# Turning the differential attention's probabilities by DMA instead of by TensorE, in the second mixers of a two-block network

## The chip, the cores and the metric

The kernel runs on one core of a Trainium2 chip. The metric is the device time of one execution in microseconds, as the median of several runs. TensorE is called PE, its weight loads PEld, VectorE DVE, ScalarE ACT, GpSimd POOL, and SyncE, which here only issues DMAs, SP.

## The reference

Sequence length is 256, width 1024. Two blocks of a first kind (a mixer of four branches and a dense SwiGLU) are followed by two of a second kind: a mixer of four branches and a feed-forward block, dense in the first and with eight experts in the second. One branch of the second mixer is differential attention: 4 heads with values of width 64, and for each head two sets of queries and keys of width 32. With causal mask and relative bias,

```python
p1 = softmax(q1 @ k1.T * 32 ** -0.5 + bias)      # 256 x 256, causal
p2 = softmax(q2 @ k2.T * 32 ** -0.5 + bias)
o  = (p1 - lam * p2) @ v                         # then a norm per head
```

For the product with the values, PE contracts over the partitions, so the probabilities must stand with the keys on the partitions. The scores come out with the queries on the partitions, so each head's difference p1 - lam * p2 has to be turned: three 128x128 blocks (the upper right one is zero by the mask).

## The kernel before, in words

All matrices stream from memory as chunks of 1 MB (128 x 2048 float32) through a ring of 6 (`raw`). ACT rounds a chunk to `w_hi`, DVE forms the rest `w_lo` in place (L2006), and PE multiplies three times per block (hi by hi, lo by hi, hi by lo: L869 to L871). One chunk is one *position* of a mixer, called a gemm half in what follows: 24 matmuls. `fetch` on SP waits until PE has freed a ring slot, so SP runs five chunks ahead of PE.

The order of the work around the stream is written out by hand. Behind the gemm half of a position PE runs `attend2(k, pos)`, DVE and ACT run `work2(k, pos)`. In front of its own `work2` each of DVE and ACT converts the chunk that PE needs two positions later. The table `G2` says which PSUM banks a position claims, `UP_AT` behind which positions a chunk of branch weights is multiplied (`branch_pair`, L1221 to L1223: behind 14, 18, 22 and 24).

The differential attention of a second mixer works on two pairs of heads. Position 12 (17 for the second pair) computes the scores; DVE and ACT do the softmax and DVE writes p1 - lam * p2 into `P2m` (L2394, L2398), which it signals per head by `dif_p`. Position 14 (19) turns the blocks on PE (`transposes_to`, L851), and DVE (L2404) and ACT copy them back from PSUM into `P2m`. Position 15 (20) multiplies with the values (`values_across`, L949), position 16 (21) turns the result.

Other operands are turned by DMA already, by a helper pair on POOL. `split_halves` (L2851) copies 256 float32 columns as two planes of 16 bit words into one of two `planes` buffers; SP then issues a transposing DMA (L810) into `planes_t`; `join_halves` (L2858) puts the words together again and counts `gturn_ready`. `plane()` numbers these blocks. The table `TURNED2` gives the position at which SP, in its stream of weight fetches, waits for a block's split (`planes_out`) and issues its DMA. In a second mixer these blocks are `aq`, `ak`, `at`, `cx`, `cb`; POOL does them in `mix2`, in that order, and goes on to `merge` (sums of the branches, L2969).

Of the kernel before, what the change touches and what calls it, by code (L numbers as in the profile page):

```python
# [16 lines left out]
P = 128  # L17
# [13 lines left out]
FB = 256  # L31
# [172 lines left out]
def expert_stream(v):  # L204
# [15 lines left out]
}  # L220
G2 = {
    5: [(f"as{h}", [h]) for h in range(4)],
    8: [("pl", [0])], 9: [(("yT", 2), [2])], 10: [("dqk", [0, 1])], 11: [(("yT", 0), [2])], 12: [(f"ds{i}", [i]) for i in range(4)], 14: [("dt0", [0]), ("dt1", [1])], 15: [("do0", [2])], 16: [("dy0", [2])],
    17: [(f"ds{i + 4}", [i]) for i in range(4)], 19: [("dt2", [0]), ("dt3", [1])], 20: [("do1", [2])], 21: [("dy1", [2])], 23: [(("yT", 3), [3])],
}


TURNED1 = (("gt", 8, 6), ("rt", 13, 4), ("xs", 17, 4), ("y1", 19, 2), ("y2", 23, 2))
UP_AT = {14: 0, 18: 1, 22: 2, 24: 3}
Y_AT = {9: 2, 11: 0, 15: 1, 23: 3}  # L230
TURNED2 = (("aq", 2, 2), ("ak", 3, 2), ("at", 7, 6), ("cx", 10, 2), ("cb", 11, 2))


def y_turn(k, i):
# [11 lines left out]
def program(nc, a, out, stop=99):  # L246

    ctx = ExitStack()
    with ctx:
# [246 lines left out]
        def at(name, l, n=1):  # L496

            return l * STEPS[name] + n
# [347 lines left out]
        def _(pe):  # L846
# [287 lines left out]
            def attend2(k, pos):  # L1134
                l = k[1]
                if pos == 5:
                    pe.wait_ge(T["kq2_lo"], at("kq2_lo", l, 2))
                    strip_scores(k, [f"as{h}" for h in range(4)], 64, lambda h: h // 2)
                elif pos == 11:
                    pe.wait_ge(free[X[2]], use((k, "yT", 0), X[2]))  # L1140
                    pe.wait_ge(gturn_ready, turned_no(k, "at", 5))
                    values_across((k, "yT", 0), X[2], lambda h: P2m[:, h, :], U2["va"])
                elif pos == 8:
                    gemm_waits(k, 3)
                    if l == 0:
                        pe.wait_ge(par2_loaded, 16 * NPAR2)
                    b = X[0]
                    pe.wait_ge(free[b], use((k, "pl"), b))
                    for pair in range(2):
                        for t, cols, w in ((0, slice(pair * S, pair * S + S), slice(0, S)),  # L1150
                                           (1, slice(pair * S + P, pair * S + S), slice(S, S + P))):
                            for g in (2 * pair, 2 * pair + 1):
                                last = mm(bank[b][strip(g), cols], u[:, t, U2["pc"] + g * 64:U2["pc"] + g * 64 + 64], poolw[:, g, w],
                                          start=t == 0, stop=t == 1)
                    last.then_inc(full[b], 1)
                elif pos == 9:
                    b, key = X[2], (k, "yT", 2)
                    pe.wait_ge(free[X[0]], ev((k, "pl"), X[0]))
                    pe.wait_ge(free[b], use(key, b))
                    for pair in range(2):  # L1160
                        for g in (2 * pair, 2 * pair + 1):
                            last = mm(bank[b][strip(g), pair * S:pair * S + S], wgrp[strip(g), l, pair, :], plT[strip(g), pair, :],
                                      start=True, stop=True)
                    last.then_inc(full[b], 1)
                elif pos == 10:
                    gemm_waits(k, 4)
                    for i, o in ((0, U2["qd"]), (1, U2["kd"])):
                        transposes_to((k, "dqk"), X[i], [u[:, t, o + p * P:o + p * P + P] for p in range(2) for t in range(NT)])
                elif pos in (12, 17):
                    r = 0 if pos == 12 else 1  # L1170
                    for i in range(2):
                        pe.wait_ge(free[X[i]], ev((k, "dqk"), X[i]))
                    strip_scores(k, [f"ds{4 * r + i}" for i in range(4)], 32, lambda i: r)
                elif pos in (14, 19):
                    r = 0 if pos == 14 else 1
                    for i in range(2):
                        pe.wait_ge(T["dif_p"], at("dif_p", l, 2 * r + i + 1))
                        transposes_to((k, f"dt{2 * r + i}"), X[i], [P2m[:, 2 * i, j * P:j * P + P] for j in range(3)])
                elif pos in (15, 20):
                    r = 0 if pos == 15 else 1  # L1180
                    b = X[2]
                    pe.wait_ge(free[b], use((k, f"do{r}"), b))
                    for i in range(2):
                        pe.wait_ge(free[X[i]], ev((k, f"dt{2 * r + i}"), X[i]))
                    values_across((k, f"do{r}"), b, lambda h: P2m[:, 2 * h, :], U2["vd"] + 128 * r, 1)
                elif pos in (16, 21):
                    b, key = X[2], (k, f"dy{0 if pos == 16 else 1}")
                    pe.wait_ge(free[b], use(key, b))
                    for t in range(NT):
                        last = tr(bank[b][:, t * S:t * S + P], oT2[:, t * P:t * P + P])  # L1190
                    last.then_inc(full[b], 1)
# [326 lines left out]
        def _(act):  # L1518
# [246 lines left out]
            def work2(k, pos):  # L1765
                l = k[1]
                if pos % 2 == 1:
                    gemm_out(k, pos // 2)
                if pos == 4:
                    for i, name, scale in ((2, "aq", 0.125), (0, "ak", 1.0)):  # L1770
                        act.wait_ge(gturn_ready, turned_no(k, name, 1))
                        go(kq2[:, i], aturn[:, i // 2], ACT.Copy, scale=scale).then_inc(T["kq2_hi"], 1)
                elif pos == 10:
                    key = (k, "dqk")
                    for i, scale in ((0, 1.0), (2, 32 ** -0.5)):
                        b = X[1 if i == 0 else 0]
                        wait_full(key, b)
                        go(kq2[:, i].rearrange("p a b -> p (a b)"), bank[b][:, :], ACT.Copy, scale=scale).then_inc(T["kq2_hi"], 1)
                elif pos == 5:
                    for h in range(4):  # L1780
                        softmax_exp((k, f"as{h}"), X[h], h, P2m[:, h, :], T["moba_exp"])
                elif pos == 8:
                    wait_full((k, "pl"), X[0])
                    evac(0, X[0], plT[:, :, :].rearrange("p a b -> p (a b)"), bank[X[0]][:, :])
                elif pos in (12, 17):
                    r = 0 if pos == 12 else 1
                    for i in range(4):
                        softmax_exp((k, f"ds{4 * r + i}"), X[i], i, P2m[:, i, :], T["dif_exp"])
                elif pos in (14, 19):
                    r = 0 if pos == 14 else 1  # L1790
                    i = 1
                    wait_full((k, f"dt{2 * r + i}"), X[i])
                    evac(0, X[i], P2m[:, 2 * i, :], bank[X[i]][:, 0:384])
                elif pos in (15, 20):
                    wait_full((k, f"do{0 if pos == 15 else 1}"), X[2])
                    evac(0, X[2], oT2[:, :], bank[X[2]][:, 0:S])
                elif pos == 21:
                    act.wait_ge(T["d_ss"], at("d_ss", l))
                    rsqrt(small[:, 48:56], small[:, 48:56], HD, eps2, T["d_rstd"])
# [146 lines left out]
            n = 0  # L1946
# [44 lines left out]
        def _(dve):  # L1991
# [345 lines left out]
            def work2(k, pos):  # L2337
# [40 lines left out]
                elif pos in (12, 17):  # L2378
# [12 lines left out]
                    for i in range(2):  # L2391
# [3 lines left out]
                        link(last)  # L2395
                        for t, s in ((0, slice(0, P)), (1, slice(P, 3 * P))):
                            cc = 40 + 4 * t + 2 * i
                            last = V.scalar_tensor_tensor(out=P2m[:, 2 * i, s], in0=P2m[:, 2 * i, s], scalar=small[:, cc:cc + 1],  # L2398
                                                          in1=P2m[:, 2 * i + 1, s], op0=ALU.mult, op1=ALU.add)
                        last.then_inc(T["dif_p"], 1)  # L2400
                elif pos in (14, 19):
                    r = 0 if pos == 14 else 1
                    wait_full((k, f"dt{2 * r}"), X[0])
                    V.tensor_copy(P2m[:, 0, :], bank[X[0]][:, 0:384]).then_inc(free[X[0]], 1)  # L2404
                elif pos in (16, 21):
                    r = 0 if pos == 16 else 1
                    b, key = X[2], (k, f"dy{r}")
# [423 lines left out]
        def _(pool):  # L2831
# [101 lines left out]
            def mix2(k):  # L2933
# [17 lines left out]
                for i, (name, o) in enumerate((("cx", U2["cb"]), ("cb", U2["bb"]))):  # L2951
                    for t in range(NT):
                        split_halves((k, name, t), u[:, t, o:o + 256])
                    for t in range(NT):
                        join_halves((k, name, t), cturn[:, i, :, t * P:t * P + P])

            def merge(k):
                l, first = k[1], k[0] == "mix1"
# [155 lines left out]
```

## Time and profile before

| | |
|---|---|
| median of 3 runs | 2463.44 us (2463.38 to 2463.61) |
| profiled execution | 2463.62 us |
| its span | 2462.0 us |
| PE busy | 2443.0 us (99%) |
| DVE, ACT, POOL busy | 1825.6, 1525.6, 369.9 us |
| granted TensorE clock | 0.999 of full |
| transposing DMAs | 124, 3.2 us to landing (median) |

The span runs from the first to the last recorded instruction; the execution's own time is 1.62 us longer. The two second mixers lie at about 903 to 1090 and 1290 to 1475 us of the span.

### The profile page before, as it was taken

The numbers are of one execution on the slowest core, as the hardware profiler recorded it, in microseconds if no ns is written. First come the engines' busy times: TensorE is split into PE (matmuls) and PEld (weight loads), VectorE is DVE, ScalarE is ACT, GpSimd is POOL, SyncE is SP. The second block draws the span as 40 slices with busy tenths as digits, with TensorE's granted clock in tenths as the row PEclk, the third lists the DMA queues.
The fourth block names the chain that finished last, engine by engine and source line by source line (L and its number), as shares of the span: only waits on it lengthen the run. The fifth ranks groups of instructions, "written<-read, shape, count | busy, mean of one in ns | idle before, by whom it ended". The sixth has DMA issues, their size and how long they took to land.

```text
span 2462.0 us, 31798 instructions
## 1 busy us (share of the span) xinstructions
PE 2443.0 (99%) x11518; PEld 1998.5 (81%) x11518; DVE 1825.6 (74%) x1841; ACT 1525.6 (62%) x1587; POOL 369.9 (15%) x383
## 2 busy tenths in 40 slices
PE   8999999999999999999999999999999999999998
PEld 7888888888888887888888887888888888888887
DVE  6788655668765555665555768988889889988998
ACT  6665544656554455555445556777777777777776
POOL 0522111043022123112104113000000000000011
PEclk9999999999999999999999999999999999999999
DMA  6565566556556676556656557999999999999996
GB/s 259 182 187 172 185 216 205 173 172 191 172 177 215 210 216 197 184 172 208 216 188 203 180 183 303 375 378 378 387 373 386 375 386 373 385 370 391 366 401 270
DMA packets 158429, 650.02 MB, mean 264 GB/s; under 512 B 77950, under 2 KB 78326, under 8 KB 83585
## 3 DMA queue, kind: packets, MB, share of 16 engines
q1 hardware_dynamic: 153328, 632.90, 72.2%
q0 software_dynamic: 4720, 15.57, 1.7%
q8 instruction: 58, 0.95, 0.2%
q10 hardware_dynamic: 288, 0.33, 0.0%
q14 instruction: 35, 0.28, 0.0%
HBM read 625.00 MB, written 7.48 MB: 257 GB/s over the span
## 4 chain that ended last, share of the span: by engine, by line
PE 99%; DMA 0%; ACT 0%; issue 0%; DVE 0%; ACTq 0%; SPq 0%; DVEq 0%
PE bank L869 14%; PE bank L871 13%; PE bank L870 13%; PE bank L1437 8%; PE bank L1435 8%; PE bank L1436 8%; PE bank L1408 4%; PE bank L1410 4%; PE bank L1409 4%; PE bank L884 4%; PE bank L886 4%; PE bank L885 4%; PE bank L851 3%; PE bank L949 1%; PE bank L1251 1%; PE bank L1253 1%
## 5 line engine op out<-in xcount | busy, mean ns | idle before, releaser
L2006 DVE TENSOR_TENSOR w_lo<-raw,w_hi 128x2048 fp32r<-128x2048 f32 x583 | 1346.3, 2311 | 416.5 <-ACT w_hi L1528 402.6
L1528 ACT ACTIVATE w_hi<-raw 128x2048 fp32r<-128x2048 f32 (+1 forms) x588 | 1119.9, 1906 | 320.2 <-PE bank L886 117.3
L869 PE MATMUL bank<-w_hi,xhi 128*128 128x512 f32 x1456 | 576.8, 396 | 1.1 <-issue 0.4
L870 PE MATMUL bank<-w_hi,xlo 128*128 128x512 f32 x1456 | 567.6, 390 | 0.0
L871 PE MATMUL bank<-w_lo,xhi 128*128 128x512 f32 x1456 | 567.5, 390 | 0.0
L1435 PE MATMUL bank<-w_hi,xhi 128*128 128x512 f32 x896 | 358.5, 400 | 0.7 <-issue 0.7
L1437 PE MATMUL bank<-w_lo,xhi 128*128 128x512 f32 x896 | 350.0, 391 | 0.0
L1436 PE MATMUL bank<-w_hi,xlo 128*128 128x512 f32 x896 | 349.5, 390 | 0.0
L869 PEld LDWEIGHTS bank<-w_hi,xhi 128*128 128x128 f32 x1456 | 273.5, 188 | 66.9 <-issue 7.0
L871 PEld LDWEIGHTS bank<-w_lo,xhi 128*128 128x128 f32 x1456 | 273.5, 188 | 58.1
L870 PEld LDWEIGHTS bank<-w_hi,xlo 128*128 128x128 f32 x1456 | 273.8, 188 | 54.3
L1437 PEld LDWEIGHTS bank<-w_lo,xhi 128*128 128x128 f32 x896 | 168.2, 188 | 35.5
L1435 PEld LDWEIGHTS bank<-w_hi,xhi 128*128 128x128 f32 x896 | 168.3, 188 | 32.8 <-issue 1.1
L1436 PEld LDWEIGHTS bank<-w_hi,xlo 128*128 128x128 f32 x896 | 168.6, 188 | 31.5
L1408 PE MATMUL bank<-w_hi,ghi 128*128 128x512 f32 x448 | 175.2, 391 | 0.1
L1410 PE MATMUL bank<-w_lo,ghi 128*128 128x512 f32 x448 | 174.4, 389 | 0.0
L1409 PE MATMUL bank<-w_hi,glo 128*128 128x512 f32 x448 | 174.3, 389 | 0.0
L3008 POOL DMA_DIRECT2D expert_rows<-y x7 | 4.1, 584 | 742.9 <-ACT y L1528 742.9
L1528 ACT ACTIVATE ghi<-bank 128x256 fp32r<-128x256 f32 x118 | 45.0, 384 | 108.6 <-PE bank L851 108.6
L884 PE MATMUL bank<-w_hi,ghi 128*128 128x512 f32 x264 | 103.5, 392 | 0.0
L886 PE MATMUL bank<-w_lo,ghi 128*128 128x512 f32 x264 | 102.8, 389 | 0.0
L885 PE MATMUL bank<-w_hi,glo 128*128 128x512 f32 x264 | 102.7, 389 | 0.0
(398 smaller groups left out, 2550.5 us busy)
## 6 DMA issues: line engine op xcount, KB each, us to landing
raw<-in_wexpert SPq DMA_DIRECT2D x336, 1024.0 KB, 5.1
raw<-in_wdense SPq DMA_DIRECT2D x248, 1024.0 KB, 4.9
expert_rows<-y POOLq DMA_DIRECT2D x7, 512.0 KB, 4.7
planes_t<-planes SPq DMA_TRANSPOSE x124, 3.2
expert_rows<-back POOLq DMA_DIRECT2D x3, 512.0 KB, 4.2
x<-in_x SPq DMA_DIRECT2D x2, 512.0 KB, 5.0
raw<-in_wdense SPq DMA_DIRECT2D x4, 256.0 KB, 6.2
biasT<-bias_rows POOLq DMA_DIRECT2D x1, 1024.0 KB, 6.7
```

The costliest lines, as they stand in the source:

```text
L869: mm(bank[banks[t]][:, :], xhi[:, k0 + k, tok], wh, start=start and k == 0, stop=False)
L870: mm(bank[banks[t]][:, :], xlo[:, k0 + k, tok], wh, start=False, stop=False)
L871: last = mm(bank[banks[t]][:, :], xhi[:, k0 + k, tok], wl, start=False, stop=stop and k == 3)
L884: mm(b, xh, hi[:, h, o:o + 512], start=first and k == 0, stop=False)
L1408: mm(dst, ghi[:, m, j % 2, :], hi[:, h, w], start=first, stop=False)
L1409: mm(dst, glo[:, m, j % 2, :], hi[:, h, w], start=False, stop=False)
L1410: return mm(dst, ghi[:, m, j % 2, :], lo[:, s, w], start=False, stop=final)
L1435: mm(bank[b][:, :], xhi[:, kt, 0:P], hi[:, h, w], start=kt == 0, stop=False)
L1436: mm(bank[b][:, :], xlo[:, kt, 0:P], hi[:, h, w], start=False, stop=False)
L1437: last = mm(bank[b][:, :], xhi[:, kt, 0:P], lo[:, s, w], start=False, stop=kt == KT - 1)
L1528: return nc.scalar.activation(dst, src, f, **kw)
L2006: V.tensor_tensor(lo[:, c % RAW, :], raw[:, c % RAW, :], hi[:, c % HI, :].bitcast(F32), ALU.subtract).then_inc(lo_ready, 1)
```

## The change

The PE transposes of positions 14 and 19, their PSUM banks and the copies back are removed. The difference of a pair's second head is written to `P2m[:, 1]` instead of `P2m[:, 2]`, so that a pair fills 768 columns in a row. These are three blocks of 256 columns, which POOL splits and joins in place and SP turns: `dt0` at positions 13 and 14, `dt1` at 17 and 18. PE waits for the third block's join in front of the product with the values.

```diff
-    8: [("pl", [0])], 9: [(("yT", 2), [2])], 10: [("dqk", [0, 1])], 11: [(("yT", 0), [2])], 12: [(f"ds{i}", [i]) for i in range(4)], 14: [("dt0", [0]), ("dt1", [1])], 15: [("do0", [2])], 16: [("dy0", [2])],
-    17: [(f"ds{i + 4}", [i]) for i in range(4)], 19: [("dt2", [0]), ("dt3", [1])], 20: [("do1", [2])], 21: [("dy1", [2])], 23: [(("yT", 3), [3])],
+    8: [("pl", [0])], 9: [(("yT", 2), [2])], 10: [("dqk", [0, 1])], 11: [(("yT", 0), [2])], 12: [(f"ds{i}", [i]) for i in range(4)], 15: [("do0", [2])], 16: [("dy0", [2])],
+    17: [(f"ds{i + 4}", [i]) for i in range(4)], 20: [("do1", [2])], 21: [("dy1", [2])], 23: [(("yT", 3), [3])],
-TURNED2 = (("aq", 2, 2), ("ak", 3, 2), ("at", 7, 6), ("cx", 10, 2), ("cb", 11, 2))
+TURNED2 = (("aq", 2, 2), ("ak", 3, 2), ("at", 7, 6), ("cx", 10, 2), ("cb", 11, 2), ("dt0", 13, 3), ("dt1", 17, 3))
...
-                elif pos in (14, 19):
-                    r = 0 if pos == 14 else 1
-                    for i in range(2):
-                        pe.wait_ge(T["dif_p"], at("dif_p", l, 2 * r + i + 1))
-                        transposes_to((k, f"dt{2 * r + i}"), X[i], [P2m[:, 2 * i, j * P:j * P + P] for j in range(3)])
...
-                    for i in range(2):
-                        pe.wait_ge(free[X[i]], ev((k, f"dt{2 * r + i}"), X[i]))
-                    values_across((k, f"do{r}"), b, lambda h: P2m[:, 2 * h, :], U2["vd"] + 128 * r, 1)
+                    pe.wait_ge(gturn_ready, turned_no(k, f"dt{r}", 2))
+                    values_across((k, f"do{r}"), b, lambda h: P2m[:, h, :], U2["vd"] + 128 * r, 1)
...
-                    evac(0, X[i], P2m[:, 2 * i, :], bank[X[i]][:, 0:384])
...
-                            last = V.scalar_tensor_tensor(out=P2m[:, 2 * i, s], in0=P2m[:, 2 * i, s], scalar=small[:, cc:cc + 1],
+                            last = V.scalar_tensor_tensor(out=P2m[:, i, s], in0=P2m[:, 2 * i, s], scalar=small[:, cc:cc + 1],
...
-                    V.tensor_copy(P2m[:, 0, :], bank[X[0]][:, 0:384]).then_inc(free[X[0]], 1)
...
+                for r in range(2):
+                    for i in range(3):
+                        if i < 2:
+                            pool.wait_ge(T["dif_p"], at("dif_p", l, 2 * r + i + 1))
+                            split_halves((k, f"dt{r}", i), rows[:, i * FB:i * FB + FB])
+                        else:
+                            join_halves((k, f"dt{r}", 0), rows[:, 0:FB].rearrange("p (m n) -> p m n", m=2))
+                            split_halves((k, f"dt{r}", i), rows[:, i * FB:i * FB + FB])
+                    for i in (1, 2):
+                        join_halves((k, f"dt{r}", i), rows[:, i * FB:i * FB + FB].rearrange("p (m n) -> p m n", m=2))
```

On PE, at position 14 of the first second mixer, the rows before are these (`ident_t` is the identity; the rows behind the transposes are the branch product):

```order
L871 MATMUL bank<-w_lo,xhi 128x512
L851 MATMUL bank<-ident_t,P2m 128x128 [waits bank_free4,dif_p]
L851 MATMUL bank<-ident_t,P2m 128x128 x2
L851 MATMUL bank<-ident_t,P2m 128x128 [waits bank_free5,dif_p]
L851 MATMUL bank<-ident_t,P2m 128x128 x2
L1221 MATMUL bank<-w_hi,xhi 128x512 [waits bank_free2,bank_free3,bank_free6,lo_ready]
```

In the changed kernel the branch product follows the gemm half directly, and the product with the values at position 15 waits for the counter of the joins (`gated_turned` is the semaphore behind `gturn_ready`):

```order
L871 MATMUL bank<-w_lo,xhi 128x512
L949 MATMUL bank<-P2m,u 64x256 [waits gated_turned,bank_free6]
L949 MATMUL bank<-P2m,u 64x256
L949 MATMUL bank<-P2m,u 64x128 x2
L869 MATMUL bank<-w_hi,xhi 128x512 [waits lo_ready,bank_free3,bank_free2]
```

The wait on the two banks of the turned blocks is gone there, and that on the last join has come in its place.

On SP, the stream of fetches behind the last `cb` transposes of that mixer was one run of 24 chunks, and now has six transposing DMAs in it:

```order
 L810 DMA_TRANSPOSE planes_t<-planes_128 128x4x128 x2
-L796 DMA raw<-in_wdense 128x2048 x24
+L796 DMA raw<-in_wdense 128x2048 x2
+L810 DMA_TRANSPOSE planes_t<-planes_128 128x4x128 x2
+L796 DMA raw<-in_wdense 128x2048 x2
+L810 DMA_TRANSPOSE planes_t<-planes_128 128x4x128
+L796 DMA raw<-in_wdense 128x2048 x3
+L810 DMA_TRANSPOSE planes_t<-planes_128 128x4x128 x2
+L796 DMA raw<-in_wdense 128x2048 x2
+L810 DMA_TRANSPOSE planes_t<-planes_128 128x4x128
+L796 DMA raw<-in_wdense 128x2048 x15
```

Each of these DMAs waits for its split, and the fetches behind it wait with it.

## Rows read from the trace of the kernel before

**Rows 1.** The page: busy time, the chain that ended last, one group, one DMA issue.

```profile
PE 2443.0 (99%) x11518; PEld 1998.5 (81%) x11518; DVE 1825.6 (74%) x1841; ACT 1525.6 (62%) x1587; POOL 369.9 (15%) x383
...
PE 99%; DMA 0%; ACT 0%; issue 0%; DVE 0%; ACTq 0%; SPq 0%; DVEq 0%
...
L1528 ACT ACTIVATE w_hi<-raw 128x2048 fp32r<-128x2048 f32 (+1 forms) x588 | 1119.9, 1906 | 320.2 <-PE bank L886 117.3
...
raw<-in_wdense SPq DMA_DIRECT2D x248, 1024.0 KB, 4.9
```

**Rows 2.** Timeline of PE, first turn: start us, us, engine, line, what [idle before].

```profile
987.58 0.39 PE L871 MATMUL bank<-w_lo,xhi 128*128 128x512 f32 x1
987.81 0.81 PE L851 MATMUL bank<-ident_t,P2m 128*128 128x128 f32 x6
...
988.93 0.39 PE L1223 MATMUL bank<-w_lo,xhi 128*128 128x512 f32 x1
```

**Rows 3.** Timeline of PE, position 18, where nothing stands between gemm and branch.

```profile
1017.90 0.39 PE L871 MATMUL bank<-w_lo,xhi 128*128 128x512 f32 x1
1018.13 0.39 PE L1221 MATMUL bank<-w_hi,y_hi 128*128 128x512 f32 x1
...
1023.34 0.39 PE L1223 MATMUL bank<-w_lo,y_hi 128*128 128x512 f32 x1
```

**Rows 4.** Groups by line and shape, PE: busy us, mean ns | idle before.

```profile
L851 PE MATMUL bank<-ident_t,P2m 128*128 128x128 f32 x24 | 3.3, 272 | 0.0
```

**Rows 5.** Timeline of DVE, attention turn and both pairs of heads.

```profile
943.41 2.28 DVE L2006 TENSOR_TENSOR w_lo<-raw,w_hi 128x2048 fp32r<-128x2048 f32 x1
...
982.66 0.75 DVE L2398 SCALAR_TENSOR_TENSOR P2m<-P2m,small 128x128 f32<-128x128 f32 x2
...
983.90 0.75 DVE L2398 SCALAR_TENSOR_TENSOR P2m<-P2m,small 128x128 f32<-128x128 f32 x2
984.57 2.28 DVE L2006 TENSOR_TENSOR w_lo<-raw,w_hi 128x2048 fp32r<-128x2048 f32 x1
...
1018.43 0.75 DVE L2398 SCALAR_TENSOR_TENSOR P2m<-P2m,small 128x128 f32<-128x128 f32 x2
...
1020.33 4.49 DVE L2006 TENSOR_TENSOR w_lo<-raw,w_hi 128x2048 fp32r<-128x2048 f32 x2
```

**Rows 6.** Timeline of PE, the two products with the values, first second mixer.

```profile
999.45 0.87 PE L949 MATMUL bank<-P2m,u 128*64 128x256 f32 x8
...
1035.22 0.87 PE L949 MATMUL bank<-P2m,u 128*64 128x256 f32 x8
```

**Rows 7.** Timeline of POOL, first second mixer.

```profile
940.85 0.61 POOL L2851 COPY planes<-P2m 128x512 uint16<-128x512 uint16 x1 [15.15 <-DVE P2m L2105]
...
944.17 2.67 POOL L2858 COPY P2m<-planes_t 128x512 uint16<-128x512 uint16 x2 [1.89 <-DMA planes_t<-planes]
...
974.69 1.17 POOL L2858 COPY cturn<-planes_t 128x512 uint16<-128x512 uint16 x1 [3.79 <-DMA planes_t<-planes]
...
1025.57 7.10 POOL L2969 TENSOR_TENSOR u<-u,gates 128x512 f32<-128x512 f32 x4 [48.17 <-DVE gates L2454]
1053.31 7.09 POOL L2969 TENSOR_TENSOR u<-u,gates 128x512 f32<-128x512 f32 x4 [20.64 <-DVE gates L2454]
```

**Rows 8.** Timeline of SP's DMA issues, first second mixer.

```profile
968.89 0.33 SPq L796 DMA_DIRECT2D raw<-in_wdense  x1
970.37 2.56 SPq L810 DMA_TRANSPOSE planes_t<-planes  x2
```

**Rows 9.** Instructions on the tile P2m, POOL: ns shortest/median/longest, first and last start.

```profile
L2851 POOL COPY planes<-P2m x12: 609/613/2672, 940.8 to 1342.9; 128x512 uint16<-128x512 uint16 x12
L2858 POOL COPY P2m<-planes_t x12: 660/1364/2634, 944.2 to 1346.8; 128x512 uint16<-128x512 uint16 x12
```

**Rows 10.** Instructions on the tile planes: the transposing DMAs, issue and landing.

```profile
L810 SPq DMA_TRANSPOSE planes_t<-planes x124: 1190/1209/2229, 66.0 to 1359.3; - x124
...
DMA to landing us min/median/max: 2.4/3.2/7.2
```

More of the change, by code:

```diff
@@ L1788, in work2 @@
                         softmax_exp((k, f"ds{4 * r + i}"), X[i], i, P2m[:, i, :], T["dif_exp"])
[L1789 to L1792, printed above, removed]
-                    evac(0, X[i], P2m[:, 2 * i, :], bank[X[i]][:, 0:384])
                 elif pos in (15, 20):
@@ L2397, in work2 @@
                             cc = 40 + 4 * t + 2 * i
-                            last = V.scalar_tensor_tensor(out=P2m[:, 2 * i, s], in0=P2m[:, 2 * i, s], scalar=small[:, cc:cc + 1],
+                            last = V.scalar_tensor_tensor(out=P2m[:, i, s], in0=P2m[:, 2 * i, s], scalar=small[:, cc:cc + 1],
                                                           in1=P2m[:, 2 * i + 1, s], op0=ALU.mult, op1=ALU.add)
                         last.then_inc(T["dif_p"], 1)
-                elif pos in (14, 19):
-                    r = 0 if pos == 14 else 1
-                    wait_full((k, f"dt{2 * r}"), X[0])
-                    V.tensor_copy(P2m[:, 0, :], bank[X[0]][:, 0:384]).then_inc(free[X[0]], 1)
                 elif pos in (16, 21):
```

## The prediction

> **What bounds the kernel now.** I read the page first. TensorE (PE) is busy for 2443.0 of 2462.0 us, and the chain that ended last is 99% PE [rows 1]. The list of waits, asked for PE alone over both second mixers, is empty: there PE never stops for another engine. So the change can only gain what its removed instructions take from PE, and only lose where its new wait stops PE. Next I read PE's timeline at the turns, then the stretch from the softmax to the product with the values on DVE, POOL and SP, to see how much time the new route has.
>
> **What is removed.** Four times (two mixers, two pairs of heads) PE turns six 128x128 blocks: 24 transposes, 3.3 us busy [rows 4]. Busy time is not the price, since PE overlaps its instructions. The price is how far the next matmuls are pushed back. Where gemm and branch product follow with nothing between, 24 steps go from 1017.90 to 1023.34, 0.227 us each, and the boundary itself costs nothing extra (1017.90 to 1018.13) [rows 3]. At the first turn the third matmul behind it (L1223) starts at 988.93; three steps after the last L871 at 987.58 it would start at 988.26 [rows 2]. One turn therefore costs 0.67 us, four cost 2.7 us. Bounds: 4 x 0.81 = 3.25 us if all of a turn's busy time [rows 2] came back; 24 x 0.272 = 6.5 us if each transpose counted alone [rows 4]. I take 2.7, since it is read from the starts of the neighbours. The evacuations of the turned banks (a DVE copy and an ACT copy at each turn) go too; neither engine sets the end, so they count as nothing.
>
> **What is added.** Per pair of heads: three splits on POOL (L2851), three transposing DMAs on SP's queue, three joins on POOL (L2858), and PE's wait for the last join in front of the value product. None of this is on PE, and POOL is idle there: after the last cturn join it waits until 1025.57 [rows 7]. The question is whether the last join is ready when PE arrives. A split or a join takes 0.61 to 2.67 us and a transposing DMA lands 2.4 to 7.2 us after its issue [rows 9, 10]. What makes a copy long is visible at the attention turn of the first half: a pair of joins starts at 944.17, while DVE's w_lo runs from 943.41 to 945.69, and takes 2.67 instead of 2 x 0.67 us [rows 5, 7]: POOL stands until the w_lo ends, and a copy then takes some 0.6.
>
> First pair. The probabilities of the first head are ready at 982.66 + 0.75 = 983.41, of the second at 983.90 + 0.75 = 984.65 [rows 5]. Split 0 ends about 984.0; its DMA lands some 2.7 us later, as at the attention turn (split at 940.85 for 0.61, join at 944.17) [rows 7], at 986.7. Split 1 meets the w_lo of 984.57 to 986.85 [rows 5] and ends about 987.45. Join 0 follows to 988.1, split 2 to 988.7. SP meanwhile issues DMA 1 (1.2 us each [rows 10]) until 988.7, then the weight fetch that has stood behind it, then DMA 2. That last one queues behind a 1 MB fetch. The nearest case: fetch issued at 968.89, transposes from 970.37 [rows 8], join at 974.69 [rows 7], so 5.8 us from the fetch's issue. That gives 988.7 + 5.8 = 994.5, and the last join ends at 995.2, or 997.1 at its longest. PE reaches the product at 999.45 now [rows 6], without the turn at 998.78. Margin 3.6 us, or 1.7.
>
> Second pair. Ready at 1018.43 + 0.75 = 1019.18 [rows 5], the second head 1.24 later as in the first pair, at 1020.42. Here two w_lo follow each other, 1020.33 to 1024.82 [rows 5]. If split 1 gets in between them it ends at 1023.2, join 0 at 1025.4, split 2 at 1026.0; SP issues DMA 1 until 1024.45, then the fetch, and DMA 2 lands at 1024.45 + 5.8 = 1030.3; the last join ends at 1030.9 to 1032.9. PE arrives at 1035.22 [rows 6], less the turn in between, 1034.55 (the turn of the first pair moves both ends alike). Margin 1.7 to 3.6 us. If split 1 has to wait for both w_lo: 1025.4, fetch at 1026.65, landing at 1032.45, join 1033.1 to 1035.1, at worst 0.5 us late. No copy of the run shows that (the longest is 2.67 us), so I take the first.
>
> So all of it hides behind two gemm halves, a branch product and the value product's own gemm half, and the added work costs nothing on PE.
>
> **What stands behind the new waits.** On SP, weight fetches. At the second pair SP stands at its place in the stream (a fetch freed when the gemm half of position 16 ends) from about 1005.7 (one product, 0.8 us, and one gemm half, 24 x 0.227, behind 999.45 [rows 6]) until split 0, and the fetch for the slot freed after position 17 leaves at 1024.45. It lands 4.9 us later and is converted by ACT and DVE in 1.9 + 2.3 us [rows 1, 5]: ready at about 1033.6. PE takes that chunk one gemm half after the product at 1035.22, 0.8 + 24 x 0.227 us later, at 1041.5. Some 8 us remain, so no weight is late; the later fetches catch up two at a time. On POOL the merging sums (L2969, 7.10 us from 1025.57 [rows 7]) come behind the last join, some 6 to 7 us later; the next of them start only at 1053.31, and PE needs none of these before the end of the mixer. On PE the value product waits alone.
>
> **The sum.** The profiled execution took 2463.62 us, of which 1.62 lie outside the span; 2463.62 - 2.7 = 2460.9. The median is 0.18 below that execution: 2463.44 - 2.7 = 2460.8. That is 0.11% less. I call a change within 0.2% (4.9 us) no change.
>
> **The rivals.**
> 1. *Part of the gain is waited back.* One copy too many meets a w_lo, above all at the second pair, where two w_lo follow each other: late by 0.5 to 1 us in each mixer, or by 0.7 at all four. The sum is 2.7 - 1 to 2.7 - 2.8: 2461.8 to 2463.5. For it: margins of 1.7 us are less than one 2.67 us copy. Against: each margin already holds the w_lo that lies in the way.
> 2. *The last join is late at all four places, and the kernel slower.* Every copy behind split 0 waits out a w_lo (2.67, joins 2.63) and DMA 2 takes the longest landing [rows 9, 10]: 984.65 + 2.67 + 2.63 + 2.67 = 992.6, + 7.2 + 2.63 = 1002.5, which is 3.7 us after 998.78. Four times, less the gain: 14.8 - 2.7 = +12.1, 2475.6. It decides from 0.67 us of lateness per place (slower at all), and from 1.9 us each (over 0.2%). Against: three copies in a row all held, and the 7.2 together, are the extremes of 24 copies and 124 transposes. The Trainium skill speaks against the change here: "VectorE: DVE Perf Modes" (Rules for kernel authors) advises TensorE for a 128x128 transpose when PSUM will do as the target, and gives 390 ns there against 1309 ns by DMA (The three transpose paths). By that page alone the change would be a loss. The trace's own pair, 0.67 us for six blocks on PE against 3.2 us median landing for one DMA [rows 2, 10], agrees with its order, but it counts only where PE waits for the landing. And "Trainium Architecture — The Big Picture" (What this means for kernel authors) calls the port shared by DVE and GpSimd an exclusive lock; the pair of joins at 944.17 agrees, and this is what would feed this rival.
> 3. *More than the neighbours' starts show.* All 24 transposes count fully: 2463.4 - 6.5 = 2456.9. Against it is [rows 2].
> 4. *Nothing but noise, because PE's weights come late.* Excluded above by some 8 us; counted into rival 2.
>
> **How the numbers follow.** Forecast 0.68, rival 1 0.24, rival 2 (with 4) 0.05, rival 3 0.03. Forecast and rival 1 lie within 0.2%: same 0.92, faster 0.03, slower 0.05. The time is that of the forecast, 2460.8. The range runs from 2460.0 (the 3.25 us bound, a little noise below it) to 2463.5, the upper end of rival 1; below and above it lie rivals 2 and 3 and a little of rival 1.
>
> **What would show it.** Right: PE's line has no L851 from P2m, the matmul behind positions 14 and 19 starts 0.23 us after the gemm's last, the value products show no idle time before them, the last join of each pair ends before PE's last gemm matmul, and the span falls by 2.7 us. POOL's copies from and to P2m rise from 24 to 48, SP's transposes from 124 to 136. Wrong: idle PE time in front of the product's matmuls with the join or the DMA as its releaser (rivals 1 and 2), or in front of a gemm with DVE's w_lo as releaser (late weights); a last DMA that lands more than 7 us behind its issue; splits that wait for two w_lo.

## The result, and the profile after

The changed kernel takes 2467.49 us (median of 22 runs) against 2463.55 for the kernel before: 1.0016 times as long, with an interval of [1.001, 1.0022]. It is 3.9 us slower: 0.16%, inside the 0.2% that the prediction called no change, but by this many runs a loss. The forecast was 2.7 us faster, and the range ended at 2463.5. One run of the changed kernel took 8338.94 us, and no trace of it is kept; the other 21 lie between 2466.99 and 2468.09. The span of the profiled execution is 2466.4 us (2462.0 before) and the mean granted clock is 0.999 in both.

The page of the changed kernel: busy time and the chain that ended last.

```profile
PE 2441.7 (99%) x11494; PEld 1996.6 (81%) x11494; DVE 1828.2 (74%) x1837; ACT 1524.9 (62%) x1583; POOL 401.1 (16%) x407
...
PE 96%; POOL 1%; issue 1%; DVE 1%; DMA 1%; ACT 1%; SPq 0%; ACTq 0%; DVEq 0%; POOLq 0%
```

PE lost its 24 instructions, POOL gained 24 and 31 us, SP has 136 transposes instead of 124. What is new against [rows 1] is the second line: POOL, DVE and DMA now have a share of the chain. PE waits for them, and its waits name the places (us in total, times, longest):

```profile
PE bank L949 <- POOL P2m L2843: 4.7, 4, 1.7
PE bank L869 <- DVE w_lo L1995: 1.8, 2, 0.9
```

L949 is the product with the values, which stops at all four places for the last join. L869 begins a gemm half, and one gemm half in each mixer stops for its `w_lo`; that wait is not for the turned blocks. PE's timeline in the first second mixer, with the idle time in brackets:

```profile
987.57 0.39 PE L871 MATMUL bank<-w_lo,xhi 128*128 128x512 f32 x1
987.80 0.39 PE L1215 MATMUL bank<-w_hi,xhi 128*128 128x512 f32 x1
...
988.25 0.39 PE L1217 MATMUL bank<-w_lo,xhi 128*128 128x512 f32 x1
...
993.01 0.39 PE L1217 MATMUL bank<-w_lo,xhi 128*128 128x512 f32 x1
...
994.31 0.50 PE L869 MATMUL bank<-w_hi,xhi 128*128 128x512 f32 x1 [0.91 <-DVE w_lo L1995]
...
999.67 0.39 PE L871 MATMUL bank<-w_lo,xhi 128*128 128x512 f32 x1
1001.72 0.87 PE L949 MATMUL bank<-P2m,u 128*64 128x256 f32 x8 [1.66 <-POOL P2m L2843]
...
1036.46 0.39 PE L871 MATMUL bank<-w_lo,xhi 128*128 128x512 f32 x1
1037.51 0.87 PE L949 MATMUL bank<-P2m,u 128*64 128x256 f32 x8 [0.67 <-POOL P2m L2843]
```

The first three lines answer to [rows 2]: the branch product now follows the gemm half 0.23 us later, and its third matmul starts at 988.25 instead of 988.93. The 0.67 us of the turn came back, as read. All of it is lost again within 14 us, and more: 0.91 in front of the gemm half at 994.31 and 1.66 in front of the product.

**Where the product's wait comes from.** SP's DMA issues behind the second transposing DMA of each pair (start, time from the first to the end of the last, count):

```profile
988.95 0.59 SPq L796 DMA_DIRECT2D raw<-in_wdense  x1
993.43 0.33 SPq L796 DMA_DIRECT2D raw<-in_wdense  x1
993.80 1.20 SPq L810 DMA_TRANSPOSE planes_t<-planes  x1
...
1026.95 1.06 SPq L796 DMA_DIRECT2D raw<-in_wdense  x2
1028.95 1.60 SPq L810 DMA_TRANSPOSE planes_t<-planes  x1
```

and POOL's copies at the same places:

```profile
985.07 2.61 POOL L2836 COPY planes<-P2m 128x512 uint16<-128x512 uint16 x1 [0.99 <-DVE P2m L2387]
988.11 0.67 POOL L2843 COPY P2m<-planes_t 128x512 uint16<-128x512 uint16 x1 [0.42 <-DMA planes_t<-planes]
988.72 0.81 POOL L2836 COPY planes<-P2m 128x512 uint16<-128x512 uint16 x1
990.25 0.67 POOL L2843 COPY P2m<-planes_t 128x512 uint16<-128x512 uint16 x1 [0.71 <-DMA planes_t<-planes]
999.29 2.28 POOL L2843 COPY P2m<-planes_t 128x512 uint16<-128x512 uint16 x1 [8.37 <-DMA planes_t<-planes]
...
1025.64 2.73 POOL L2843 COPY P2m<-planes_t 128x512 uint16<-128x512 uint16 x1
1028.32 0.61 POOL L2836 COPY planes<-P2m 128x512 uint16<-128x512 uint16 x1
...
1036.11 1.25 POOL L2843 COPY P2m<-planes_t 128x512 uint16<-128x512 uint16 x1 [6.58 <-DMA planes_t<-planes]
```

The third split is finished at 988.72 + 0.81 = 989.53. Its DMA leaves at 993.80, 4.3 us later. Between the second and the third DMA SP has two fetches, and the second (993.43) may leave only when PE has freed a ring slot, at the end of the branch product (993.01 + 0.39). The DMA then lands at 999.29, 5.9 us behind that fetch, and the last join meets a `w_lo` of DVE (998.76 to 1001.05, below) and takes 2.28 us. A join of 0.67 us would have ended at 999.96, ahead of the end of PE's last gemm matmul (999.67 + 0.39 = 1000.06): the wait took the late landing and the `w_lo` together.

The second pair is late in another way. Both fetches could leave at once, and the third DMA left as soon as its split was done (1028.32 + 0.61 = 1028.93), so no slot held it up. It landed at 1036.11, 7.2 us behind its issue. The join again met a `w_lo` (1034.55 to 1036.84) and took 1.25 us; PE's last gemm matmul ended at 1036.46 + 0.39 = 1036.85.

**Where the w_lo's wait comes from.** DVE's timeline of the changed kernel:

```profile
988.12 3.07 DVE L2360 SCALAR_TENSOR_TENSOR ybT<-cturn,par,ybT 128x255 f32<-128x255 f32 x4
...
991.97 2.29 DVE L1995 TENSOR_TENSOR w_lo<-raw,w_hi 128x2048 fp32r<-128x2048 f32 x1
...
998.76 2.29 DVE L1995 TENSOR_TENSOR w_lo<-raw,w_hi 128x2048 fp32r<-128x2048 f32 x1
...
1034.55 2.29 DVE L1995 TENSOR_TENSOR w_lo<-raw,w_hi 128x2048 fp32r<-128x2048 f32 x1 [2.12 <-ACT w_hi L1522]
```

and the same work in the kernel before, with the start of the gemm half on PE that uses this `w_lo`:

```profile
987.41 1.79 DVE L2371 SCALAR_TENSOR_TENSOR ybT<-cturn,par,ybT 128x255 f32<-128x255 f32 x4
...
989.97 2.29 DVE L2006 TENSOR_TENSOR w_lo<-raw,w_hi 128x2048 fp32r<-128x2048 f32 x1
...
993.92 0.39 PE L869 MATMUL bank<-w_hi,xhi 128*128 128x512 f32 x1
```

These four operations belong to the convolution branch (DVE's block `pos == 13`). While POOL copies (988.11 to 990.92) they take 3.07 us instead of 1.79. Two shorter groups ahead of them grew by some 0.36 us each under the first two splits (0.54 to 0.91 at 983.32, 0.61 to 0.96 at 987.12). So the `w_lo` behind them starts 2.00 us later and ends at 994.26, and PE, whose branch product ends at 993.40, waits for it.

**The balance.** Turns gone -2.7, product waits +4.7, `w_lo` waits +1.8: +3.8 us. The medians differ by +3.9, but the spans of the two profiled executions, from which the waits are read, by +4.4. The rest is that a stop costs a little more than its recorded idle time; the first matmul behind the one at 994.31, for instance, took 0.50 us instead of 0.39. The starts show the whole: the first product begins 14.15 us behind the gemm matmul at 987.57, against 11.87 (999.45 behind 987.58) before, and the second 35.79 us behind the first, against 35.77 [rows 2, 6]. That is +2.3 us in the first mixer.

### The profile page after: what moved, and what is told of

It reads as the page before. It is cut to its first block, busy times and chain, and to the rows that moved or that the text cites. A ratio compares the mean times of both kernels' runs of the same rounds, so it can differ in the third digit from the quotient of the medians.

```text
span 2466.4 us, 31770 instructions
## 1 busy us (share of the span) xinstructions
PE 2441.7 (99%) x11494; PEld 1996.6 (81%) x11494; DVE 1828.2 (74%) x1837; ACT 1524.9 (62%) x1583; POOL 401.1 (16%) x407
## 4 chain that ended last, share of the span: by engine, by line
PE 96%; POOL 1%; issue 1%; DVE 1%; DMA 1%; ACT 1%; SPq 0%; ACTq 0%; DVEq 0%; POOLq 0%
PE bank L869 13%; PE bank L870 13%; PE bank L871 13%; PE bank L1429 8%; PE bank L1431 8%; PE bank L1430 8%; PE bank L1402 4%; PE bank L1404 4%; PE bank L1403 4%; PE bank L884 4%; PE bank L885 4%; PE bank L886 4%; PE bank L851 3%; PE bank L949 1%; PE bank L1247 1%
## 5 line engine op out<-in xcount | busy, mean ns | idle before, releaser
L869 PE MATMUL bank<-w_hi,xhi 128*128 128x512 f32 x1456 | 576.8, 396 | 2.5 <-DVE w_lo L1995 1.8
L869 PEld LDWEIGHTS bank<-w_hi,xhi 128*128 128x128 f32 x1456 | 273.6, 188 | 69.4 <-issue 7.5
L1403 PE MATMUL bank<-w_hi,glo 128*128 128x512 f32 x448 | 174.3, 389 | 0.0
L2836 POOL COPY planes<-gprod 128x512 uint16<-128x512 uint16 x60 | 41.3, 717 | 385.7 <-DVE gprod L2527 385.7
```

What stands on the lines that cost most here:

```text
L869: mm(bank[banks[t]][:, :], xhi[:, k0 + k, tok], wh, start=start and k == 0, stop=False)
L1403: mm(dst, glo[:, m, j % 2, :], hi[:, h, w], start=False, stop=False)
```

## The experiments

Two claims had to be tested. The first, called A where an expectation names it, is that the product waits come from the place of the third DMA on SP, behind two fetches of which one waits for a slot. Its rival, called B, is the one that the prediction priced: the copies on POOL that wait out DVE's `w_lo`. The second claim, called C, is that the `w_lo` waits come from POOL's copies beside the convolution block on DVE.

### The third DMA behind the second

```diff
-    plane((k, name, i), c + pos_step(k, pos + i // NT + RAW - 1))
+    plane((k, name, i), c + pos_step(k, pos + (0 if name[0] == "d" else i // NT) + RAW - 1))
```

All three DMAs of a pair are issued one behind the other, in front of the fetches.

> The third transposing DMA of each pair takes the place of the first two in SP's stream, with no weight fetch between them. Theory A (its place behind two weight fetches is what makes the last join late): the waits of the value products (4.7 us in the changed kernel's profile, 1.66 at the first and 0.67 at the second pair of each mixer) go, the 0.9 us waits for DVE's w_lo stay: 2467.5 - 4.7 = 2462.8 us. Theory B (the copies on POOL that wait out DVE's w_lo are what makes it late): the last join stays behind PE's arrival and the time within 1 us of 2467.5.

Measured: 2462.86 against 2463.36, ratio 0.9998 [0.9989, 1.0007]. SP's row, the last join on POOL, PE at the turn that is gone and at the product, and PE's only wait in these stages:

```profile
984.24 7.00 SPq L810 DMA_TRANSPOSE planes_t<-planes  x3
```
```profile
992.52 2.10 POOL L2843 COPY P2m<-planes_t 128x512 uint16<-128x512 uint16 x1 [1.30 <-DMA planes_t<-planes]
```
```profile
987.71 0.39 PE L871 MATMUL bank<-w_lo,xhi 128*128 128x512 f32 x1
...
999.81 0.87 PE L949 MATMUL bank<-P2m,u 128*64 128x256 f32 x8
```
```profile
PE bank L869 <- DVE w_lo L1995: 1.2, 2, 0.6
```

The join is done at 994.62, 5.2 us ahead of the product, although it still took 2.10 us. The last join is still long and the wait is gone: a changed order on SP alone removes it, and B alone would have kept it. The `w_lo` waits remain, as they should if they have another cause. By the recorded idle time -2.7 + 1.2 = -1.5 would be the sum. By the starts the product comes 12.10 us behind 987.71, 0.23 later than before, so the stop of 0.61 us cost 0.90 beside the 0.67 gained; -2.7 + 2 x 0.9 = -0.9. The medians differ by -0.5, with an interval that holds both sums.

### One fetch between, as the prediction had counted

```diff
-    plane((k, name, i), c + pos_step(k, pos + i // NT + RAW - 1))
+    plane((k, name, i), c + (pos_step(k, pos + RAW - 1) + i // NT if name[0] == "d" else pos_step(k, pos + i // NT + RAW - 1)))
```

> One weight fetch between the second and the third transposing DMA of each pair, as the prediction's sum had it, in place of two. Theory A, with the prediction's own chain: the last DMA of the first pair lands at about 994.8, that of the second about 1031, both ahead of PE; no wait in front of the products, those for w_lo (0.6 to 0.9 us per mixer) stay: 2462.8 us, as e1. If even one fetch ahead is too much (theory B, or a landing later than the 5.8 us taken): above 2464 us, with the waits of the products back.

Measured: 2462.62 against 2463.21, ratio 0.9997 [0.9988, 1.0006]. SP's issues behind the second transposing DMA of each pair, then POOL's last joins of both pairs:

```profile
988.70 0.58 SPq L796 DMA_DIRECT2D raw<-in_wdense  x1
989.34 1.20 SPq L810 DMA_TRANSPOSE planes_t<-planes  x1
...
1027.00 1.20 SPq L810 DMA_TRANSPOSE planes_t<-planes  x1
```
```profile
995.24 1.51 POOL L2843 COPY P2m<-planes_t 128x512 uint16<-128x512 uint16 x1 [4.57 <-DMA planes_t<-planes]
...
1031.09 0.68 POOL L2843 COPY P2m<-planes_t 128x512 uint16<-128x512 uint16 x1 [3.51 <-DMA planes_t<-planes]
```

This is the kernel that the prediction worked out: fetch at 988.70 (predicted 988.7), landings at 995.24 and 1031.09 (994.5 and 1030.3), no product wait. The first landing is 6.5 us behind the fetch instead of 5.8. The last DMA of the second pair lands 4.1 us behind its issue with one fetch ahead of it, where it took 7.2 with two. The arithmetic of the chain held; the chain in the changed kernel was another one. What is left above the forecast of 2460.8, 1.8 us, is C's: PE's only wait in these stages is the one for `w_lo`.

### The first pair alone

```diff
-    plane((k, name, i), c + pos_step(k, pos + i // NT + RAW - 1))
+    plane((k, name, i), c + pos_step(k, pos + (0 if name == "dt0" else i // NT) + RAW - 1))
```

> The third transposing DMA is put behind the second for the first pair of each mixer only; the second pair keeps its two fetches in between. Theory A: the first pairs' waits (1.66 us each) go, the second pairs' (0.67 us each) and those for w_lo (0.6 each, as in e1) stay: 2462.9 + 1.3 = 2464.2 us. If the second pairs' wait came from the first pairs' (a late start that is carried on), it goes too: 2462.9 us.

Measured: 2464.19 against 2463.54, ratio 1.0003 [0.9994, 1.0012]. PE's wait in front of the product:

```profile
PE bank L949 <- POOL P2m L2843: 1.3, 2, 0.7
```

The two product waits that are left are those of the second pairs, 0.66 us each. So the second pair's wait does not come from the first's. In the changed kernel the first costs more: there the second fetch has to wait for a slot, and the join meets more of a `w_lo` (2.28 us against 1.25).

### The third DMA one step later

```diff
-    plane((k, name, i), c + pos_step(k, pos + i // NT + RAW - 1))
+    plane((k, name, i), c + pos_step(k, pos + i // NT * (2 if name[0] == "d" else 1) + RAW - 1))
```

> The third transposing DMA of each pair is put one position later in SP's stream. Theory A: at the first pair it now waits for the slot that PE frees only when the gemm half in front of the product ends (about 1000 us of the span), lands 5.8 us behind that fetch, and the product waits some 6.6 us in place of 1.7; at the second pair it moves behind one more fetch, some 1 to 2.5 us more: 2467.5 + 2 x 4.9 + 2 x (1 to 2.5) = 2479 to 2482 us. Theory B: no change beyond 1 us, 2467.5 us.

Measured: 2489.79 against 2463.36, ratio 1.0108 [1.0093, 1.0124], slower than expected by 8 to 11 us. PE at three of the four products, POOL's last join in front of the first, then the sum of the product waits, then the first stretch behind the first product (us, busy time and count of PE, PEld, DVE, ACT and POOL, granted clock, DMA share, GB/s):

```profile
1005.56 1.54 PE L949 MATMUL bank<-P2m,u 128*64 128x256 f32 x8 [6.42 <-POOL P2m L2843]
...
1046.80 0.87 PE L949 MATMUL bank<-P2m,u 128*64 128x256 f32 x8 [3.60 <-POOL P2m L2843]
...
1445.30 1.55 PE L949 MATMUL bank<-P2m,u 128*64 128x256 f32 x8 [2.81 <-POOL P2m L2843]
```
```profile
1004.75 0.66 POOL L2843 COPY P2m<-planes_t 128x512 uint16<-128x512 uint16 x1 [14.28 <-DMA planes_t<-planes]
```
```profile
PE bank L949 <- POOL P2m L2843: 19.4, 4, 6.6
```
```profile
1005.56:1010.61 5.05, 5.05 (x16) 3.63 (x17) 1.34 (x3) 2.98 (x4) 0.00 (x0) 0.50 0.02 3
```

The sign and the place are A's. The last join took 0.66 us here, with no `w_lo` beside it, and PE still waited 6.42: a late landing stops PE without any long copy. The size is not explained by waits alone: 19.4 + 1.5 for the `w_lo` - 2.7 = 18.2, and 26.4 was measured. The rest is the clock: behind three of the four stops (6.42, 6.59 and 2.81 us, not behind 3.60) the granted clock was 0.50 for about 5 us, and the product took 1.54 instead of 0.87. From the start of the product to the start of the eighth block of the gemm half behind it PE needed 8.2 us, where the kernel without a stop there (both edits together, below) needs 5.7. Three times 2.5 is 7.4, together 25.6 of the 26.4.

### The convolution block later, alone

```diff
-                elif pos == 13:
+                elif pos == 14:
```

This is DVE's convolution block; SP is as in the changed kernel.

> The changed kernel, with only DVE's block for the convolution branch moved from position 13 to 14; the third DMA keeps its place. If the two causes simply added, the 0.9 us waits for w_lo would go: 2467.5 - 1.8 = 2465.7 us. Theory A with C: the third DMA of the first pair still waits for the slot that PE frees at the end of the branch product, which lies ahead of the removed wait, so its landing stays where it is, PE arrives 0.9 us sooner at the product and waits there 0.9 us longer (2.5 in place of 1.7): 2467.5 us again, the 0.9 us wait for w_lo gone.

Measured: 2470.36 (2467.03 to 2472.04, 7 runs) against 2463.54, ratio 1.0028 [1.0017, 1.004]; the median is 2.9 us above what A with C forecast. PE in the profiled execution, which is the fastest of them:

```profile
1000.94 0.87 PE L949 MATMUL bank<-P2m,u 128*64 128x256 f32 x8 [2.71 <-POOL P2m L2843]
```

The wait on `w_lo` is gone, so this `w_lo` was late because it stood behind the convolution block. That the block was late because of POOL's copies rests on its 3.07 us against 1.79, and on the kernel without a turn, below. But the product's wait has grown from 1.66 to 2.71: PE only reaches the same landing earlier (its last gemm matmul starts at 997.85 instead of 999.67). At 2467.03 this execution is what A forecasts. The other runs are slower, up to 5 us, and the mean granted clock of each run goes with its time: 0.999 in the two of 2467.03 and 2467.72, 0.998 in the two of 2469.93 and 2470.36, 0.997 in the three of 2471.56 to 2472.04. A thousandth of 2470 is 2.5 us.

### The same kernel once more, for its spread

> The kernel of e3 once more, for a second profile, since its runs lie between 2467.0 and 2472.0 us. If the spread comes from TensorE's clock, a profile of a run near 2470 or 2472 us shows the granted clock at about half for some us behind one or both of the 2.7 us stops in front of the first pairs' products, worth about 2.7 us each (24 transposed steps as in e4), and the same waits as the first profile. If it comes from elsewhere, the clock stays at 1.0 and the waits are longer. A run near 2467 us tells nothing.

One execution, 2468.91 (span 2467.3, in the one above 2465.4). The product and the stretch behind it in this execution:

```profile
1000.94 1.54 PE L949 MATMUL bank<-P2m,u 128*64 128x256 f32 x8 [2.71 <-POOL P2m L2843]
```
```profile
1000.94:1004.00 3.06, 3.06 (x12) 2.19 (x13) 0.27 (x1) 1.48 (x4) 0.00 (x0) 0.51 0.48 201
```

and the stretch in the execution above:

```profile
1000.94:1004.00 3.06, 3.06 (x18) 2.41 (x19) 0.88 (x2) 2.15 (x4) 0.00 (x0) 1.00 0.49 203
```

Same instruction, same start, same stop of 2.71 us; the clock is 0.51 in one and 1.00 in the other, which is most of the 1.9 us between the spans. With the clocks listed above, the spread of this kernel's runs goes with TensorE's clock. That the runs of 2471 to 2472 had two stretches at half speed is an estimate from these means; no trace of such a run is kept.

### Both edits together

> As e1, and DVE's block for the convolution branch is moved from position 13 to 14, behind the conversion that PE waited for. Theory C (POOL's new copies slow that block and so make w_lo late by 0.9 us per mixer) with theory A: 2467.5 - 4.7 - 1.8 = 2461.0 us, with no wait of PE left in the second mixers. If C is wrong (w_lo late because its weights arrive late): as e1, 2462.8 us, with the 0.9 us waits still there.

Measured: 2460.72 against 2463.36, ratio 0.999 [0.9981, 0.9999]. DVE, then PE:

```profile
984.47 4.90 DVE L1995 TENSOR_TENSOR w_lo<-raw,w_hi 128x2048 fp32r<-128x2048 f32 x2
...
990.70 2.08 DVE L2360 SCALAR_TENSOR_TENSOR ybT<-cturn,par,ybT 128x255 f32<-128x255 f32 x4
```
```profile
992.78 0.39 PE L869 MATMUL bank<-w_hi,xhi 128*128 128x512 f32 x1
...
998.31 0.87 PE L949 MATMUL bank<-P2m,u 128*64 128x256 f32 x8
```

PE has no wait left in the second mixers; neither row has idle time before it. The two `w_lo` follow each other in front of the convolution block, which is late for nobody. This version leaves nothing out and beats both kernels: 2.6 us below the one before, with an interval that just excludes equality, and 6.8 below the changed one. Its 2460.72 lies within 0.1 us of the forecast of 2460.8: with both causes removed, the change brings what the prediction had said.

### No turn at all

```diff
-TURNED2 = (..., ("cx", 10, 2), ("cb", 11, 2), ("dt0", 13, 3), ("dt1", 17, 3))
+TURNED2 = (..., ("cx", 10, 2), ("cb", 11, 2))
...
-                    pe.wait_ge(gturn_ready, turned_no(k, f"dt{r}", 2))
+                    pe.wait_ge(T["dif_p"], at("dif_p", l, 2 * r + 2))
```

POOL's splits and joins of the probabilities go too, so the product reads them unturned. It bounds what any way of turning them can bring.

> The turning of the differential attention's probabilities is left out altogether (the product with the values reads them unturned): neither PE, nor POOL, nor a DMA turns them. All theories: the price of the PE turns read from the neighbours' starts, 4 x 0.67 us, comes back and nothing else: 2463.5 - 2.7 = 2460.8 us, no wait of PE. If each of the 24 transposes counted with its own duration: 2457 us.

Measured: 2460.49 against 2463.36, ratio 0.9989 [0.998, 0.9998]. DVE:

```profile
987.01 1.79 DVE L2360 SCALAR_TENSOR_TENSOR ybT<-cturn,par,ybT 128x255 f32<-128x255 f32 x4
```

The gain is 2.9 us, against 2.7 from the neighbours' starts. The convolution block is back at 1.79 us and no `w_lo` wait is left: without POOL's copies the second cause is gone.

## Why the prediction was wrong

**The removed work** was right: 0.67 us at the first turn, 2.9 in all by the kernel without a turn. Rival 3 (6.5 us) falls, as argued.

**The step that failed** is "then the weight fetch that has stood behind it, then DMA 2". Two fetches stand there. One position between the second and the third DMA (18 and 19, each five ahead of the block's own) is two steps of the stream, because the branch chunk behind position 18 counts as a step too (`UP_AT`); at the second pair it is the one behind 22. The order of SP shown with the change has `x2` there. The row that the price came from, one fetch from 968.89 and two transposes [rows 8], gave about the right price (5.8 us; 6.5 and 6.1 measured in the kernel with one fetch) for a chain that the changed kernel doesn't have. At the first pair the second fetch is not merely another megabyte: it is issued when PE frees its slot, so the DMA behind it was tied to the end of PE's branch product, a time that no earlier split could move. The landing came 4.8 us later than predicted (999.29 for 994.5). At the second pair it came 5.8 later (1036.11 for 1030.3); 2.2 of these are the shift of the whole pair (probabilities ready at 1020.66 + 0.75 = 1021.41 for 1019.18), which moves PE as well, and 3.6 remain. The margins were 3.6 us with a short last join and 1.7 with a long one, so the landings alone used them up, although at the first pair PE too came about 1 us later, behind its `w_lo`. Of the 6.7 us between forecast and result, the kernel with one fetch between gives back 4.9.

**"The added work costs nothing on PE"** missed a second term, some 1.8 us. The prediction let DVE's `w_lo` hold up POOL's copies, and never asked what POOL's copies do to DVE. The idle time stands in front of a gemm half with `w_lo` as releaser, the sign that it had listed for late weights (rival 4, excluded by some 8 us). But the 8 us that the weights have in hand were those of a fetch; the chunk that came late was fetched in time and converted late, behind DVE's lengthened block. In the kernel before, that `w_lo` ended at 989.97 + 2.29 = 992.26 and PE began its gemm half at 993.92: 1.66 us of slack, of which the removed turn took 0.67. The lateness of 2.00 less the 0.99 left is 1.0; 0.91 was recorded as idle time.

The Trainium skill has this in "SBUF — State Buffer" (SBUF: two separate sides): a DVE operation with two operands in SBUF and a GpSimd operation that reads SBUF exclude each other for a whole instruction, whichever begins first. The four operations of L2360 read `cturn` and `ybT`, and their 3.07 us beside POOL's copies, against 1.79 without, agree. Of the lock the prediction had used only the half in which GpSimd is the loser.

**Rival 1** named a real part of the loss, a copy too many behind a `w_lo`: the last joins take 2.28 and 1.25 us, and with 0.67 they would, by estimate, have ended at 999.96 and 1036.78, just in time. But that holds only for landings as late as these. With the third DMA behind the second the join takes 2.10 us and costs nothing, and with the DMA one step later it takes 0.66 and PE waits up to 6.6. The step that failed is the landing; the margin of 1.7 us had already held a join of 2.67. **Rival 2** had the sign and all four places. Its mechanism, three copies each as long as the longest, did not occur: at the first pair the splits took 0.61, 2.61 and 0.81 us. At the second two copies in a row were long (2.61 and 2.73), as the prediction's own chain has it, and the landing took the 7.2 us that rival 2 called an extreme, behind two fetches. The rule of the Trainium skill cited with it, from "VectorE: DVE Perf Modes" (Rules for kernel authors), that a 128x128 block is better turned by TensorE, fits the changed kernel and not the one with both edits, which is 2.6 us faster than the kernel that turns on TensorE. (The 390 and 1309 ns that the prediction quotes from there are for bf16 blocks; these are float32, turned by DMA as 16 bit planes.) What decides here is whether the consumer waits for the landing.

## What to carry to other kernels

Before costing a DMA that is added to a queue, list from the queue's order every transfer between it and its predecessor, and ask for each what it waits for: a ring fetch ties whatever stands behind it to the consumer that frees the slot. Time taken from the bound engine is also taken from the slack of everything that must be ready for it, so look at the next operand that the bound engine needs, and at which engine's work the moved work will stand beside. When two waits follow each other, removing the first alone may only lengthen the second (1.66 to 2.71 us here).

## What the runs showed of the hardware

POOL's 16 bit copies and DVE's float32 operations lengthen each other in both directions: copies of 0.61 to 0.67 us took up to 2.73 beside `w_lo`, and DVE's four took 3.07 instead of 1.79 beside the copies.

The last transposing DMA of a second pair landed 4.1 us behind its issue with one 1 MB fetch ahead of it, and 7.2 with two.

A stop of PE can cost more than itself. In these profiles stops of 6.42, 6.59 and 2.81 us were followed by about 5 us at a granted clock of 0.50, the lower of the two levels (1.2 GHz), which cost some 2.5 us more. One of 3.60 us was not, and the same stop of 2.71 us was in one execution and not in another. Those of 1.68 us and less in the changed kernel were not. In the kernel with the convolution block later, runs with a mean granted clock of 0.998 and 0.997 took on average 2.8 and 4.5 us longer than those with 0.999. What decides it stays open.
